# Expert rows and running sums side by side in DRAM: one gather per tile, output written at the end

### What is the reference?

```python
x = x + g_ax * (jnp.concatenate([ya_x, yb_x], axis=-1) @ w_out[l])
hx = _rms(x, norm_ffn[l]) * (1 + sc_fx) + sh_fx
x = x + g_fx * _moe(hx, router_w, router_b, exp_w1[l], exp_w3[l], exp_w2[l])
...
def _moe(h, router_w, router_b, w1, w3, w2):      # top-2 experts of the best group
    ...
    for e in range(N_EXPERTS):
        y = (jax.nn.silu(h @ w1[e]) * (h @ w3[e])) @ w2[e]
        out = out + gates[..., e:e + 1] * y
```

### Which lines change?

Normalised rows and sums get one DRAM tensor, whose row is a quarter of a token: 256 normalised values and then 256 of the sum. One gather of 2 KB per row brings both, into one of two buffers where there were four for the rows alone. ScalarE copies the old sum out of that buffer, and gathers wait for the copy and for the scatter of three tiles before. The scatter writes the second half of the row in DRAM. Only the first two tiles still fetch their old sums by themselves. At the end SyncE waits for all scatters and writes the output in four transfers from DRAM to DRAM. The two tensors are filled row by row in quarters (1 KB pieces) in the order of the tokens as they lie on the partitions. The last tile's result goes to another PSUM bank.

```diff
-    xn_dram = nc.dram_tensor("xn_quarters", (TRASH, QD), F32, kind="Internal").ap()
-    out_rows = out[0].rearrange("t (q n) -> (t q) n", q=CB)
-    xn_cols = xn_dram.rearrange("(r c q) n -> c r (q n)", c=GW, q=CB)
+    pair_dram = nc.dram_tensor("row_pairs", (TRASH, 2 * QD), F32, kind="Internal").ap()
+    pair_rows = pair_dram.rearrange("(t q) (z n) -> z t q n", q=CB, z=2)
...
-    out_cols = out[0].rearrange("(r c) d -> c r d", c=GW)
+    out_cols = out[0].rearrange("(r c) (q n) -> q c r n", c=GW, q=CB)
...
-        xg = [pre[:, 20480:20736], hx[:, 4608:4864], hx[:, 5504:5760], hx[:, 5760:6016]]
+        pair = [hx[:, 4608:5120], hx[:, 5504:6016]]
+        xg = [pair[i % 2][:, 0:QD] for i in range(4)]
...
         @block.sync
-            sp.wait_ge(all_out, 1)
+            last = sp.value_load(plan[0:1, 3 * NE - 1:3 * NE], min_val=NE // 2 - 1, max_val=MAXT // 4 - 1)
+            landed = sp.snap(16 * last + 16)
+            for i in range(4):
+                sp.wait_ge(y_in[i], landed)
+                sp.sem_inc(all_out, 1)
+            sp.wait_ge(all_out, 4)
+            for q in range(CB):
+                sp.dma_start(out_cols[q], pair_dram[:, QD:2 * QD].rearrange("(c r q) n -> q c r n", c=GW, q=CB)[q]).then_inc(
+                    fin_out, 16)
+            sp.wait_ge(fin_out, 16 * CB)
...
         @block.gpsimd
-            link(g.iota(tok_id[:], [[QC, NT]], base=1, channel_multiplier=GW))
+            link(g.iota(tok_id[:], [[P, NT]], base=1, channel_multiplier=1))
...
-                g.dma_start(xn_cols[QC * j:QC * (j + 1)], xn[:, j, :]).then_inc((xn_out, xn_out1)[j % 2], 16)
+                g.dma_start(pair_rows[0, P * j:P * (j + 1)],
+                            xn[:, j, :].rearrange("p (q n) -> p q n", q=CB)).then_inc((xn_out, xn_out1)[j % 2], 16)
             pool.wait_ge(x2_ready, 2 * NT)
             for j in range(NT):
-                g.dma_start(out_cols[QC * j:QC * (j + 1)], x2[:, j, :]).then_inc(acc_in, 16)
+                g.dma_start(pair_rows[1, P * j:P * (j + 1)],
+                            x2[:, j, :].rearrange("p (q n) -> p q n", q=CB)).then_inc(acc_in, 16)
...
             def gather(index, par):
-                g.indirect_dma_start(out=xg[par], out_offset=None, in_=xn_dram, in_offset=bass.IndirectOffsetOnAxis(
+                g.indirect_dma_start(out=pair[par % 2], out_offset=None, in_=pair_dram, in_offset=bass.IndirectOffsetOnAxis(
                     ap=index.bitcast(U32), axis=0), bounds_check=TRASH - 1, oob_is_err=False).then_inc(xg_in[par], 16)
...
             def scatter(par):
-                g.indirect_dma_start(out=out_rows, out_offset=bass.IndirectOffsetOnAxis(
-                    ap=cur_s[par][:].bitcast(U32), axis=0), in_=ysb[par], in_offset=None, bounds_check=TRASH - 1,
-                    oob_is_err=False).then_inc(y_in[par], 16)
+                g.indirect_dma_start(out=pair_dram, out_offset=bass.IndirectOffsetOnAxis(
+                    ap=cur_s[par][:].bitcast(U32), axis=0), in_=ysb[par], in_offset=None, element_offset=QD,
+                    bounds_check=TRASH - 1, oob_is_err=False).then_inc(y_in[par], 16)

             pool.wait_ge(xn_out, 8 * NT)
             pool.wait_ge(xn_out1, 8 * NT)
+            pool.wait_ge(acc_in, 16 * NT)
             pool.wait_ge(slots_turned, 1)
-            for n in range(2, 4):
-                gather(slot_tok[:, n:n + 1], n)
+            for n in range(2):
+                pool.wait_ge(rows_taken, n + 1)
+                gather(slot_tok[:, n + 2:n + 3], n + 2)
+                old_rows(n)
...
             def fetch_rows(h, i):
-                indexed = pool.snap(4 * h + i - 3)
+                indexed, stored = (pool.snap(n) for n in (4 * h + i - 3, 16 * h - (16 if i < 3 else 0)))
                 pool.wait_ge(cur_g_ready, indexed)
+                pool.wait_ge(y_in[(i + 1) % 4], stored)
                 pool.sem_inc(pool_step, 1)
                 gather(cur_g[i][:], i)
...
             with pool.Fori(1, last) as h:
                 for i in range(4):
-                    if i < 3:
-                        fetch_rows(h + 1, i + 1)
-                    else:
-                        fetch_rows(h + 2, 0)
-                    if i < 2:
-                        fetch_old(h, i + 2)
-                    else:
-                        fetch_old(h + 1, i - 2)
+                    fetch_rows(h + 1, i)
                     store_rows(h, i)
...
         @block.scalar
+            def old_copy(h, i):
+                if i > 1:
+                    act.wait_ge(xg_in[i], 16 * h + 16)
+                else:
+                    act.wait_ge(xg_in[i], 16 * h)
                 if not isinstance(h, int) or h:
-                    act.wait_ge(r_in[i], 16 * h)
-                    act.sem_inc(act_step, 1)
-                a.activation(cur_r[i][:], slot_tok[:, bass.ds(4 * h + i, 1)], ACT.Copy).then_inc(cur_r_ready, 1)
+                    act.wait_ge(y_ev, 4 * h + i - 2)
+                a.activation(rr[i], pair[i % 2][:, QD:2 * QD], ACT.Copy).then_inc(old_set, 1)
...
                     activation(4 * h + i + 1)
-                    index_ahead(h, i)
-                    ...
+                    old_ahead(h, i)
                     scatter_index(h, i)
+                    gather_index(h + 1, i)
...
         @block.tensor
-            def rows_out(n1, e):
+            def rows_out(n1, e, dst=Y_):
                 pe.wait_ge(t2_ev, n1)
-                pe.wait_ge(y_ev, n1)
+                if dst is Y_:
+                    pe.wait_ge(y_ev, n1)
...
-            rows_out(total, NE - 1)
+            rows_out(total, NE - 1, YL_)
```

More of the change, by code:

```diff
@@ L143, in build @@
         eT = pre[:, 21504:21632]
-        ysb = [pre[:, 21632:21888], pre[:, 21888:22144], hx[:, 4864:5120], hx[:, 5120:5376]]
+        ysb = [pre[:, 21632:21888], pre[:, 21888:22144], pre[:, 20480:20736], hx[:, 5120:5376]]
         gfx4 = pre[:, 22144:22400]
@@ L173, in build @@
                  for par in range(4)]
-        cur_r = [nc.alloc_sbuf_tensor_at(f"cur_r{par}", [P, 1], I32, offset=hx_at + 4 * (5440 + 8 * par))
-                 for par in range(4)]
         rr = [gax[:, QD * i:QD * (i + 1)] for i in range(4)]
@@ L194, in build @@
             sil_warm pad_ready bank_z row_sum_ready scale_ready hc_ready h2_ev2 rows_taken xm_scaled
-            act_ready ffn_in half_ps rws_ready logit_in roots_set cur_r_ready y_scaled act_step
+            act_ready ffn_in half_ps rws_ready logit_in roots_set old_set y_scaled act_step
             all_out first_rows""".split()
@@ L206, in build @@
          row_sum_ready, scale_ready, hc_ready, h2_ev2, rows_taken, xm_scaled, act_ready, ffn_in,
-         half_ps, rws_ready, logit_in, roots_set, cur_r_ready, y_scaled, act_step, all_out, first_rows) = [sem(n) for n in names]
+         half_ps, rws_ready, logit_in, roots_set, old_set, y_scaled, act_step, all_out, first_rows) = [sem(n) for n in names]
         xg_in = [sem(f"rows_in{par}") for par in range(4)]
         y_in = [sem(f"sums_in{par}") for par in range(4)]
-        r_in = [sem(f"old_rows_in{par}") for par in range(4)]
+        r_in = [sem(f"old_rows_in{par}") for par in range(2)]
         xsem = [sem(f"x_in{j}") for j in range(NT + NC)]
@@ L273, in chunk2 @@
             return homes[(3 * e + 2) % NH].rearrange("p (k n) -> p k n", k=4)
-        H_, Y_ = B[2], B[5]
+        H_, Y_, YL_ = B[2], B[5], B[4]
         def halves(*parts):
@@ L491, in gather, with old_rows @@
             def gather(index, par):
-                g.indirect_dma_start(out=xg[par], out_offset=None, in_=xn_dram, in_offset=bass.IndirectOffsetOnAxis(
+                g.indirect_dma_start(out=pair[par % 2], out_offset=None, in_=pair_dram, in_offset=bass.IndirectOffsetOnAxis(
                     ap=index.bitcast(U32), axis=0), bounds_check=TRASH - 1, oob_is_err=False).then_inc(xg_in[par], 16)
-            def old_rows(par):
-                g.indirect_dma_start(out=rr[par], out_offset=None, in_=out_rows, in_offset=bass.IndirectOffsetOnAxis(
-                    ap=cur_r[par][:].bitcast(U32), axis=0), bounds_check=TRASH - 1, oob_is_err=False).then_inc(r_in[par], 16)
+            def old_rows(n):
+                g.indirect_dma_start(out=rr[n], out_offset=None, in_=pair_dram, in_offset=bass.IndirectOffsetOnAxis(
+                    ap=slot_tok[:, n:n + 1].bitcast(U32), axis=0), element_offset=QD, bounds_check=TRASH - 1,
+                    oob_is_err=False).then_inc(r_in[n], 16)
@@ L504, in _ @@
             pool.wait_ge(xn_out, 8 * NT)
             pool.wait_ge(xn_out1, 8 * NT)
+            pool.wait_ge(acc_in, 16 * NT)
             pool.wait_ge(slots_turned, 1)
-            for n in range(2, 4):
-                gather(slot_tok[:, n:n + 1], n)
+            for n in range(2):
+                pool.wait_ge(rows_taken, n + 1)
+                gather(slot_tok[:, n + 2:n + 3], n + 2)
+                old_rows(n)
             pool.wait_ge(plan_in, 1)
-            pool.wait_ge(acc_in, 16 * NT)
@@ L511, in _ @@
```

(68 more changed lines are left out.)

### Where does the old version spend its time?

The page is one execution under the profiler, slowest core; times in us unless marked ns, Lnnn a source line. Parts: engine busy times, 40 slices in busy tenths (PEclk is TensorE's granted clock), DMA queues, the critical chain, the costliest instruction groups (busy, mean ns, idle before and its releaser), DMA issues.

```text
span 649.0 us, 15334 instructions
## 1 busy us (share of the span) xinstructions
PE 594.6 (92%) x5845; PEld 353.5 (54%) x5845; DVE 403.1 (62%) x934; ACT 209.9 (32%) x541; POOL 196.5 (30%) x242
## 2 busy tenths in 40 slices
PE   0899999999999999899999949999999999989984
PEld 0545544555544444455555536667666676645652
DVE  4707997667687786678778475555555555545532
ACT  6403210156978510545556441111111111101110
POOL 4034684000000000100000024555655565536541
PEclk9999999999999899999999969999999999989998
DMA  7998546831302344950000998999999999999970
GB/s 288 387 334 287 177 129 209 290 107 43 129 0 68 128 142 182 284 154 2 2 1 1 345 401 349 411 418 418 424 419 417 415 422 420 417 418 424 421 311 14
DMA packets 49908, 165.63 MB, mean 255 GB/s; under 512 B 5888, under 2 KB 22488, under 8 KB 39616
## 3 DMA queue, kind: packets, MB, share of 16 engines
q1 hardware_dynamic: 40560, 143.69, 57.2%
q0 software_dynamic: 9168, 21.16, 9.4%
q10 hardware_dynamic: 128, 0.04, 0.0%
HBM read 158.94 MB, written 9.98 MB: 260 GB/s over the span
## 4 chain that ended last, share of the span: by engine, by line
PE 69%; DVE 11%; DMA 7%; issue 4%; ACT 4%; SPq 3%; POOL 0%; DVEq 0%; POOLq 0%
PE bank L1781 19%; PE bank L1558 10%; PE bank L1796 9%; PE bank L1668 7%; PE bank L1484 7%; DMA ring<-in_exp_w_dram 6%; PE bank L1491 4%; PE bank L1645 2%; SPq L328 2%; PE bank L1620 2%; PE bank L1631 2%; DVE acct L952 2%; PE bank L1446 1%; DMA pre<-in_x_dram 1%; PE bank L1759 1%
## 5 line engine op out<-in xcount | busy, mean ns | idle before, releaser
L1558 PE MATMUL bank<-ring,hx 128*128 128x512 f32 x256 | 114.2, 601 | 5.6 <-DVE mix L1006 4.9
L1558 PEld LDWEIGHTS bank<-ring,hx 128*128 128x128 f32 x256 | 48.4, 193 | 63.9 <-issue 58.9
L1781 PE MATMUL bank<-pre 128*32 128x256 f32 x1248 | 75.3, 386 | 5.2 <-DMA pre<-in_exp_w_dram 2.2
L783 ACT ACTIVATE pre<-bank 128x128 f32<-128x128 f32 x44 | 12.3, 279 | 206.6 <-PE bank L1781 206.6
L1781 PE MATMUL bank<-ring,pre 128*32 128x256 f32 x1152 | 68.0, 379 | 4.5 <-DMA ring<-in_exp_w_dram 2.7
L1781 PEld LDWEIGHTS bank<-pre 128*32 128x32 f32 x1248 | 46.1, 111 | 29.5 <-issue 5.8
L1668 PE MATMUL bank<-ring,mix 128*128 128x512 f32 x128 | 60.7, 594 | 0.0
L1339 DVE TENSOR_TENSOR pre<-pre,ab 128x256 f32<-128x256 f32 x44 | 19.6, 445 | 63.4 <-PE bank L1781 63.2
L1781 PEld LDWEIGHTS bank<-ring,pre 128*32 128x32 f32 x1152 | 43.7, 110 | 24.4 <-issue 4.5
L496 POOL DMA_INDIRECT gax<-out_dram,cur_r x44 | 44.2, 1006 | 13.4 <-issue 10.4
L472 POOL DMA_DIRECT2D pre<-pre x1 | 0.5, 549 | 153.2 <-ACT pre L699 153.2
(11 more groups left out here) (307 smaller groups left out, 1048.7 us busy)
## 6 DMA issues: line engine op xcount, KB each, us to landing
pre<-in_exp_w_dram SPq DMA_DIRECT2D x28, 1024.0 KB
ring<-in_exp_w_dram SPq DMA_DIRECT2D x24, 1024.0 KB, 30.0
ring<-in_w_mod_dram SPq DMA_DIRECT2D x16, 1024.0 KB, 5.1
pre<-in_exp_w_dram SPq DMA_DIRECT2D x8, 2048.0 KB
ring<-in_exp_w_dram SPq DMA_DIRECT2D x6, 2048.0 KB, 21.5
ring<-in_w_in_dram SPq DMA_DIRECT2D x5, 2048.0 KB, 14.7
ring<-in_w_mod_dram SPq DMA_DIRECT2D x4, 2048.0 KB, 19.0
mix<-in_exp_w_dram SPq DMA_DIRECT2D x6, 1024.0 KB
```

The lines of the kernel that those rows point to most:

```text
L1558: ins = te.matmul(B[bank][:, :], hxT[:, k, P * j:P * (j + 1)], slot[:, k, :], start=(k == 0), stop=(k == KD - 1))
L1781: ins = te.matmul(H_[R * q:R * (q + 1), 0:2 * P].rearrange("p (w n) -> p w n", w=2), hsT[:, R * k:R * (k + 1)], w[:, k % 4, :, P * q:P * ( ...
```

### How fast was the old version?

| | |
|---|---|
| median of 3 runs | 651.27 us (650.01 to 651.39) |
| the profiled execution | 650.76 us |
| its span in the trace | 649.0 us |
| TensorE busy | 594.6 us (92%) |
| VectorE busy | 403.1 us (62%) |
| ScalarE busy | 209.9 us (32%) |
| GpSimd busy | 196.5 us (30%) |
| moved by DMA | 165.63 MB in 49908 packets |
| granted TensorE clock, mean | 0.979 |

### What was expected?

It took the expert loop as bounded twice, by TensorE (busy 48.94 of 50 us) and by DMA engines full at 420 GB/s. Terms: 10 + 1 - 2 - 1 = 8 us, so 659 us, range 653 to 666 us.

### Faster or slower?

The kernel now needs 1.3% more time.

| | before | after |
|---|---|---|
| median | 651.61 us (650.01 to 652.89, 10 runs) | 660.13 us (657.56 to 661.95, 8 runs) |
| the profiled execution's own time | 650.76 us | 659.37 us |
| its span in the trace | 649.0 us | 657.6 us |
| GpSimd busy | 196.5 us | 154.2 us |
| TensorE busy | 594.6 us | 595.9 us |

The ratio is 1.0128, with a 95% interval of 1.0109 to 1.0147: the change costs 8.5 us.

What follows compares the result with a forecast made beforehand.

Steps and rivals of the forecast that it cites:

- the copy: At the end, 2.1 MB go from DRAM to DRAM with nothing to overlap: 10 us in all.
- the start: Before the first gathers and next weights, which wait for 1 KB writes of rows and sums: later landing costs about 1 us.
- the gain in the loop: In the expert loop, fewer, longer packets from merged gathers should relieve the queues: 2 us less.
- The second bank: At the last rows, a second bank lets the last TensorE work start without waiting for the sum: 1 us less.
- The way to the other side: Halved gathered packets free the weight stream, 10 us in all, final copy costs only 6: 646 us; chance of faster 0.10.

### Why was the prediction right?

The forecast was 659 us, slower by 8 us; the measurement is 660.1, slower by 8.5. The main cause was named: the output has to be copied from DRAM to DRAM at the end, with nothing to overlap. The old kernel with this copy alone added took 657.3 us, 5.6 us more than the old kernel beside it (651.65; interval 3.3 to 6.4). The second cause is the later start of the first gathers: with the old start put back, the changed kernel stood 5.4 us over the old one instead of 8.5, so the start costs about 3 us; in two pairs of runs without the copy the same edit was worth 3.6 and 1.7 us. Copy and start together, 5.6 + 3.1 = 8.7 us, cover the loss within the noise. The direction and its main cause were foreseen. That the sum came out within 1 us is luck: the copy was put 4.4 us too high, the start 2 us too low and the gain in the loop 1 to 2 us too high, and these errors largely cancel.

- *The copy was put at 10 us; it cost 5.6.* The prediction took 4 us that any transfer needs after its issue and 5 to 10 us for the bytes, 10 in all, and added them to the old time whole. In the trace the span went on for 9.0 us behind the last scatter's landing (648.6 to 657.6), with 2.1 MB moved at 310 to 357 GB/s, counted once, in about 6.4 us of that (650.0 to 656.4). But the copy replaces the old tail: the old kernel spent 2.7 us behind its last landing (646.3 to 649.0), 2.4 of them in GpSimd's closing drain, which the copy now covers. That overlap is what the term left out.
- *The later landing at the start was put at 1 us, "since the first rows come from the TensorE"; it cost about 3.* That holds for two tiles only. The rows of the third and the fourth come from DRAM, and the fourth tile's gather started at 401.1 us instead of 398.5: it stood behind a first gather that waited for the sums, and behind a fetch of old sums. It took 10.8 us to land, and the fourth tile's products started 2.3 us later. The dearer wait is that of the weights. The prediction had the next weights wait for the writes to DRAM, and that wait hardly changed (23.6 us, before 23.0). But in both kernels SyncE also waits for the third and fourth tiles' gathers before it fills the last of the 11 weight buffers, and that took 13.1 us instead of 6.1. From 405 to 415 us the DMA engines moved 311 GB/s instead of 404, an estimate of 2.2 us of weights, and the last weights were used at 631.3 us instead of 629.5. With the old start this wait was 6.0 us, the rate 418 GB/s and the last weights were used at 629.0. How much of it is the wait for the sums and how much the order of the fetches was not separated. The 1 KB pieces are not what landed late (10.5 and 12.6 us, the 4 KB pieces 10.1 and 12.5); the new layout alone, with the old gathers, took 0.9 us more than the old kernel, with an interval that holds zero. In its trace the last weights were used at 631.3 us, so a part of the delay may be the layout's.
- *Two microseconds were to come back in the loop from fewer packets; the times show no gain.* From the fourth tile's products to those behind the last weights the loop took 217.5 us, before 218.0. The changed kernel with the old start (5.4 us over the old one) and the old kernel with the copy alone (5.6 over) agree within their spread. The mechanism itself is there, but small: from 425 to 575 us the DMA engines moved 419 to 420 GB/s in the three kernels with separate gathers and 421 to 422 in the seven with merged ones, an estimate of about 1 us over the loop. The bytes did not change and the DMA engines were full before and after. The 42 us that GpSimd saved were off the path. The two buffers did not hurt either: with four of them and gathers one tile earlier, the six waits for gathered rows after the fourth tile were gone, and the time was 660.5 us.
- *The second bank was put at 1 us.* In the trace TensorE stood 0.54 us before its last products instead of 1.47. That is 0.93 us, close to the forecast.
- *What is left over.* Copy, start, loop and bank come to 5.6 + 3.1 - 1 - 0.9 = 6.8 us of the 8.5. The rest, 1.7 us, is no more than the noise of the runs allows, and was not assigned. Part of it in the profiled execution is that TensorE, after standing 3.2 us for the last weights, took 3.51 us for the next 32 products instead of 1.93.
- *The way to the other side*, a freed weight stream and a copy of 6 us, had the copy right and the stream wrong.

One thing could have misled the reading afterwards. Without the copy the changed kernel still took 657.6 us, which looks as if the copy cost only 2 us. In the traces GpSimd's closing drain takes 8.9 us in the changed kernel, ending at 655.0 us, and the copy ends at 657.2, so taking the copy away uncovers the drain. The old kernel's drain takes 2.4 us, and there the same copy costs 5.6.

The Trainium skill, "DMA: Bandwidth & Descriptors", section "Anatomy of one DMA", gives a GpSimd transfer about 2.0 us plus its bytes over 436 GB/s. For 128 KB that is an estimate of 2.3 us by that page. The trace agrees where the queues are empty: SyncE went on 2.3 us after the last scatter began (646.3 to 648.6). The fit does not hold with the weights under way, where the fourth tile's gather of 256 KB took 10.8 us from its start. The Trainium skill, "DMA: Bandwidth & Descriptors", section "Queues, rings and completion order", has each DMA engine take its queues in turn, packet by packet; no run here shows that order.

### What carries over to other kernels?

Before transfers are merged, ask what their number costs. Here the DMA engines were full at 420 GB/s, the bytes stayed the same and the issuing engine was off the path, so merging them returned nothing that the times show, while the pass through DRAM that moved to the end had nothing to hide behind. When one gather carries two things it waits for the later of them, so look at the first gathers of a stage, and at who else waits for them: here the queue of the weights did. And before a cost is measured by leaving it out, see what else ends just beneath it: here a drain that ended 2.2 us before the copy would have hidden most of its price.

### What did the runs show of the hardware that was not expected?

GpSimd's drain at the end of the program took 2.44 us in the old kernel, in that with the copy added and in that with only the new layout, and 7.7 to 9.0 us in every kernel with merged gathers: 8.88 us where it began with the last scatter under way, 7.67 us where that had landed. What it does in this time is open.

The copy from DRAM to DRAM in 1 KB pieces ran at 310 to 357 GB/s, against the 420 GB/s of the weight stream.

TensorE's granted clock was 0.50 from 632 to 634 us in the changed kernel, the lower of its two levels, after TensorE had stood 3.2 us for the last weights. In four kernels it stood 3.21 to 3.24 us at this place, and the next 32 products took 3.36 to 3.55 us; in four others it stood 2.14 to 2.71 us, and they took 1.93. Two of the first four have the old start, so the slow products do not come with the late start alone.
